# Reordering three attention stages of a three-block transformer kernel: the first recurrence chunk, the dilated pairs and the differential heads

### What is the reference?

```python
def rwkv7_scan(r, w, k, v, a, b):          # first block, 8 heads of 64
    def step(S, inp):
        r_t, w_t, k_t, v_t, a_t, b_t = inp
        sa = jnp.einsum('bhij,bhj->bhi', S, a_t)
        S = (S * w_t[:, :, None, :] + sa[..., None] * b_t[:, :, None, :]
             + v_t[..., None] * k_t[:, :, None, :])
        y = jnp.einsum('bhij,bhj->bhi', S, r_t)
        return S, y
...
    y = y + jnp.sum(r_h * k_h * r_k.astype(f32), -1, keepdims=True) * v_h      # the "bonus"

def diff_attention_group(q, k, v, ...):    # first block, 4 heads; per block of 128 queries:
        s = jnp.einsum('bqhcd,bkhcd->bhcqk', qi, kh) * scale
        s = jnp.where(mask, s, -jnp.inf)
        p = jax.nn.softmax(s, axis=-1)
        pd = p[:, :, 0] - lam * p[:, :, 1]
        return jnp.einsum('bhqk,bkhe->bqhe', pd, vh)
...
    o = o * lax.rsqrt(jnp.mean(o * o, -1, keepdims=True) + SUBLN_EPS) * subln_w.astype(f32)

def dilated_window_attention(q, k, v, window, dilation, slopes):   # second block, 3 groups of 16 heads
    ...
    lse = jax.nn.logsumexp(scores, axis=-1)
    p = jnp.exp(scores - lse[..., None])
    out = jnp.einsum('bnrhqk,bnkrhd->bnqrhd', p, vv)
```

### Which lines change?

Three orders of work change; no arithmetic does.

- Recurrence: the first chunk's preparation moves from the chunk stage into the stage before it. Its first four steps alternate with the four steps of unit 11 on all engines; the last two bonus sums follow, then the rest of the preparation, with VectorE's bonus products between its steps. The chunk buffers get an address range of their own earlier, the bonus sums go to other banks, and the clearing of the state comes earlier.
- Dilated pairs of the second and third group: 6 steps in place of 5 between the scores and the transposes of the weights.
- Differential heads: 2 steps in front of the scores, 2 behind the first, and in each of the four query blocks one step between the next scores and the wait for the weights and one behind the transposes: twelve in all. The head's norm (sum of squares, root, scaling, split) moves into the next head; for the last head it stays at the end. The sum's bank changes from 6 to 3, and the helper that precedes the root runs for heads 0 and 3 alone.

```diff
@@ pe_diff_attend
-        yield 3
+        yield 2
         pe.wait_ge(*s["moved"]("d", "q", head))
...
         scores(0)
+        if head:
+            self.pe_diff_sum(head - 1)
         yield 2
         for i in range(TT):
             if i + 1 < TT:
                 scores(i + 1)
+            yield 1
             pe.wait_ge(*s["weighed"]("d", head, i))
             self.transposes(self.bank[6], b["pd"], i + 1).then_inc(*s["turned"].mark("d", head, i))
             yield 1
...
-        yield 2
+        if head == 3:
+            yield 1
+            self.pe_diff_sum(head)
+
+    def pe_diff_sum(self, head):
+
+        pe, s = self.pe, self.s
         pe.wait_ge(*s["squared"]("d", head))
-        self.mm(self.bank[6][:], self.c("ones"), b["sq"][:]).then_inc(*s["summed"].mark("d", head))
+        self.mm(self.bank[3][:], self.c("ones"), self.da["sq"][:]).then_inc(*s["summed"].mark("d", head))
@@ act_diff_attend
+        yield 2
+        exps(0)
         if head:
-            self.act_diff_part(head - 1)
-        yield 3
-        exps(0)
+            self.act_diff_root(head - 1)
         yield 2
         for i in range(TT):
+            yield 1
             act.wait_ge(*s["turned"]("d", head, i))
...
+            if head and i == TT - 1:
+                self.act_diff_part(head - 1)
             yield 1
+        if head:
+            act.wait_ge(*s["dve_lo"]("d", head - 1))
         act.wait_ge(*s["mixed"]("d", head, TT - 1))
...
-        yield 2
-        self.act_log_and_exp()
+        if head == 3:
+            yield 1
+            self.act_diff_root(head)
+
+    def act_diff_root(self, head):
+        act, s = self.act, self.s
+        if head in (0, 3):
+            self.act_log_and_exp()
         act.wait_ge(*s["summed"]("d", head))
-        self.act_root(b["rstd"][:], self.bank[6][:], 1.0 / P, 1e-5, "d", head)
+        self.act_root(self.da["rstd"][:], self.bank[3][:], 1.0 / P, 1e-5, "d", head)
@@ dve_diff_attend
-        yield 3
+        yield 2
+        weights(0)
         if head:
-            self.dve_diff_rest(head - 1)
-        weights(0)
+            self.dve_diff_normed(head - 1)
         yield 2
         for i in range(TT):
+            yield 1
             if i + 1 < TT:
                 weights(i + 1)
+            if head and i == TT - 1:
+                self.dve_diff_rest(head - 1)
             yield 1
-        yield 2
+        if head == 3:
+            yield 1
+            self.dve_diff_normed(head)
@@ pe_rwkv
         for c in (0, 1):
-            head_sums("rk", c, s["dve_step"]("rk", c))
+            pe.wait_ge(*s["moved"]("gate", 2 + c))
+            head_sums("rk", c, s["dve_step"]("rk", c), 1 + 2 * c)
         run(9, 10)
+        pe.wait_ge(*s["rwkv_in"]())
+        pe.wait_ge(*s["dve_step"]("state"))
+        prepare, project = self.pe_prepare(0, 0), self.pe_shifted((11,))
+        for k in range(4):
+            next(prepare)
+            next(project)
         for c in (2, 3):
-            head_sums("rk", c, s["dve_step"]("rk", c))
-        run(11)
+            pe.wait_ge(*s["scaled"]("r", 8 + c))
+            head_sums("rk", c, s["dve_step"]("rk", c), 6 - 2 * c)
+        for _ in prepare:
+            pass
@@ dve_rwkv
-        run(10, 11)
+        dve.wait_ge(*step.latest())
+        dve.memset(self.ch["X"], 0.0).then_inc(*step.mark("state"))
+        run(10)
+        dve.wait_ge(*s["rwkv_in"]())
+        prepare, project = self.dve_prepare(0, 0), self.dve_shifted((11,))
+        for k in range(4):
+            next(prepare)
+            next(project)
+        next(prepare)
         self.dve_shift(11)
-        for c in range(4):
...
+        bonus(0)
+        bonus(1)
+        dve.wait_ge(*s["copied"]("r", 11))
+        for k in range(3):
+            next(prepare)
+        bonus(2)
+        next(prepare)
+        bonus(3)
+        for _ in prepare:
+            pass
@@ pe_prepare
             if n == 1:
                 pe.wait_ge(*s["moved"]("KT", ci))
+                if ci == 0:
+                    pe.wait_ge(*s["copied"]("r", 11))
                 self.product(B[5], v, ident).then_inc(*done("VT"))
@@ pe_dilated_attend, and the same line in act_dilated_attend and dve_dilated_attend
-            yield 3 if g == 0 else 5
+            yield 3 if g == 0 else 6
```

More of the change, by code:

```diff
@@ L429, in plan_memory @@
                     rw.update(new(st2, ED=[4, NCH, LC + 1], EG=[4, T]))
[L430 to L433, removed]
                 with ExitStack() as st2:
@@ L438, in plan_memory @@
                     self.ch = {name: by_head(buf[:]) if len(buf.shape) == 2 else tuple(by_head(buf[:, n, :]) for n in (0, 1)) for name, buf in b.items()}
+            rw["dif"], rw["tmp"] = self.mix[:, 0:2, :], self.mix[:, 2:4, :]
+            rw["lora"] = rw["AR"][:, 0, 0:3, :]
+            with ExitStack() as st1:
+                rw.update(new(st1, bonus=[4, T]))
                 with ExitStack() as st2:
@@ L1067, in weights, with dve_diff_normed @@
                 *s["weighed"].mark("d", head, i))
-        yield 3
+        yield 2
+        weights(0)
         if head:
-            self.dve_diff_rest(head - 1)
-        weights(0)
+            self.dve_diff_normed(head - 1)
         yield 2
         for i in range(TT):
+            yield 1
             if i + 1 < TT:
                 weights(i + 1)
+            if head and i == TT - 1:
+                self.dve_diff_rest(head - 1)
             yield 1
-        yield 2
+        if head == 3:
+            yield 1
+            self.dve_diff_normed(head)
+    def dve_diff_normed(self, head):
+        dve, s, b = self.dve, self.s, self.da
         dve.wait_ge(*s["rooted"]("d", head))
@@ L1158, in pe_rwkv, with head_sums @@
         run = lambda *units: together((), self.pe_shifted(units))
-        def head_sums(tag, c, ready):
+        def head_sums(tag, c, ready, bank):
             pe.wait_ge(*ready)
-            self.mm(self.bank[4 + c][:], self.c("headones"), b["tmp"][:, c % 2, :]).then_inc(*s["summed"].mark(tag, c))
+            self.mm(self.bank[bank][:], self.c("headones"), b["tmp"][:, c % 2, :]).then_inc(*s["summed"].mark(tag, c))
         run(4, 5, 6)
-        head_sums("kk", 0, s["squared"]("kk", 0))
+        head_sums("kk", 0, s["squared"]("kk", 0), 4)
         run(7)
-        head_sums("kk", 1, s["squared"]("kk", 1))
+        head_sums("kk", 1, s["squared"]("kk", 1), 5)
         for k in range(3):
@@ L1179, in pe_rwkv @@
         for c in (2, 3):
-            head_sums("kk", c, s["squared"]("kk", c))
+            head_sums("kk", c, s["squared"]("kk", c), 4 + c)
         for c in range(4):
@@ L1260, in act_rwkv @@
                 run(1)
-        run(2, 3, 8, 9, 10, 11)
+        run(2, 3, 8, 9, 10)
+        prepare, project = self.act_prepare(0, 0), self.act_shifted((11,))
+        for k in range(4):
[3 more added lines that the diff above has]
+            pass
         self.act_slot()
@@ L1292, in scaled, with bonus @@
                 *step.mark("inputs", c))
+        def bonus(c):
+            dve.wait_ge(*s["summed"]("rk", c))
+            dve.wait_ge(*s["copied"]("r", 8 + c))
+            dve.tensor_tensor(b["bonus"][:, c, :], self.bank[(1, 3, 2, 0)[c]][:], b["v"][:, c, :], ALU.mult).then_inc(*step.mark("bonus", c))
         self.dve_diff_rest(3)
@@ L1323, in dve_rwkv @@
         dve.tensor_copy(b["plast"][:], b["ED"][:, :, :, LC]).then_inc(*step.mark())
-        run(10, 11)
-        self.dve_shift(11)
-        for c in range(4):
-            dve.wait_ge(*s["summed"]("rk", c))
-            dve.wait_ge(*s["copied"]("r", 8 + c))
-            dve.tensor_tensor(b["bonus"][:, c, :], self.bank[4 + c][:], b["v"][:, c, :], ALU.mult).then_inc(*step.mark("bonus", c))
+        dve.wait_ge(*step.latest())
[3 more added lines that the diff above has]
+        prepare, project = self.dve_prepare(0, 0), self.dve_shifted((11,))
+        for k in range(4):
+            next(prepare)
+            next(project)
+        next(prepare)
+        self.dve_shift(11)
+        bonus(0)
[4 more added lines that the diff above has]
+        bonus(2)
+        next(prepare)
+        bonus(3)
+        for _ in prepare:
+            pass
     def passing(self, name):
@@ L1337, in pe_chunks @@
     def pe_chunks(self):
[L1338 to L1341, removed]
         pipeline(NCH, self.pe_step, self.pe_prepare)
     def act_chunks(self):
-        together((), self.act_prepare(0, 0))
         pipeline(NCH, self.act_step_of, self.act_prepare)
     def dve_chunks(self):
[L1349 to L1353, removed]
         pipeline(NCH, self.dve_step_of, self.dve_prepare)
```

### What did one profiled run look like?

How to read it: one execution, slowest core, us unless ns; L and a number is a source line. 1 busy time by engine, 2 the same in 40 slices (tenths; PEclk the granted TensorE clock), 3 DMA queues, 4 the chain that set the end, 5 groups by cost and what they waited for, 6 DMA issues and landing times.

```text
span 3028.0 us, 37705 instructions
## 1 busy us (share of the span) xinstructions
PE 2831.9 (94%) x15800; PEld 2257.1 (75%) x15800; DVE 1269.6 (42%) x2058; ACT 1062.8 (35%) x1615; POOL 1214.1 (40%) x1012
## 2 busy tenths in 40 slices
PE   7999978889989999899989999999989979999998
PEld 5888846669868888688868888878756646688886
DVE  3231053464453220556124433245335776456621
ACT  4222244542342222333233332223444334444422
POOL 5444532340144445455433333333443312455553
PEclk9999999999999999999999999999999989999999
DMA  3222311220012223222211122132221201122222
GB/s 139 98 98 81 101 54 48 74 70 4 18 68 98 98 86 96 96 95 93 100 49 63 63 104 72 63 111 72 88 84 56 66 21 56 56 98 98 93 88 84
DMA packets 39770, 234.57 MB, mean 77 GB/s; under 512 B 4264, under 2 KB 4520, under 8 KB 19120
## 3 DMA queue, kind: packets, MB, share of 16 engines
q1 hardware_dynamic: 37104, 224.66, 21.8%
q10 hardware_dynamic: 2496, 7.50, 0.8%
HBM read 227.86 MB, written 4.28 MB: 77 GB/s over the span
## 4 chain that ended last, share of the span: by engine, by line
PE 84%; DVE 9%; ACT 3%; POOL 2%; issue 1%; DMA 0%; SPq 0%; ACTq 0%; DVEq 0%; POOLq 0%
PE bank L343 82%; PE bank L361 2%; POOL slot_lo L329 1%; DVE h_lo L569 1%; DVE x L583 1%; ACT slot_hi L317 1%; POOL acc L1908 1%; DVE y L581 1%; DVE st L1056 0%; DVE S L2945 0%; ACT vT L864 0%; DVE S L2948 0%; DVE st L2950 0%; DMA slot<-in_wstream 0%; DVE qk L2465 0%
## 5 line engine op out<-in xcount | busy, mean ns | idle before, releaser
L329 POOL TENSOR_TENSOR slot_lo<-slot,slot_hi 128x512 fp32r<-128x512 f32 (+2 forms) x964 | 1150.1, 1224 | 1741.9 <-ACT slot_hi L317 1741.9
L343 PE MATMUL bank<-h_hi,slot_hi 128*128 128x512 f32 (+1 forms) x1544 | 628.7, 407 | 73.3 <-DVE h_lo L569 41.5
L317 ACT CAST slot_hi<-slot 128x1024 fp32r<-128x1024 f32 (+2 forms) x482 | 426.4, 934 | 526.3 <-PE bank L343 519.6
L343 PE MATMUL bank<-h_hi,slot_lo 128*128 128x512 f32 (+1 forms) x1544 | 610.9, 396 | 0.0
L343 PE MATMUL bank<-h_lo,slot_hi 128*128 128x512 f32 (+1 forms) x1544 | 610.6, 395 | 0.0
L343 PEld LDWEIGHTS bank<-h_hi,slot_hi 128*128 128x128 f32 (+1 forms) x1544 | 293.9, 190 | 163.9 <-issue 54.6
L343 PE MATMUL bank<-xs_hi,slot_hi 128*128 128x512 f32 x896 | 367.5, 410 | 13.1 <-DVE xs_lo L569 12.8
L343 PE MATMUL bank<-xs_hi,slot_lo 128*128 128x512 f32 x896 | 352.1, 393 | 0.0
L343 PE MATMUL bank<-xs_lo,slot_hi 128*128 128x512 f32 x896 | 350.8, 391 | 0.0
L343 PEld LDWEIGHTS bank<-h_hi,slot_lo 128*128 128x128 f32 (+1 forms) x1544 | 293.6, 190 | 65.4 <-issue 0.9
L343 PEld LDWEIGHTS bank<-h_lo,slot_hi 128*128 128x128 f32 (+1 forms) x1544 | 294.5, 191 | 61.8 <-issue 3.8
(11 more groups left out here) (429 smaller groups left out, 3407.2 us busy)
## 6 DMA issues: line engine op xcount, KB each, us to landing
slot<-in_wstream SPq DMA_DIRECT2D x159, 1024.0 KB, 4.9
slot<-in_wstream SPq DMA_DIRECT2D x48, 704.0 KB, 4.3
slot<-in_wstream SPq DMA_DIRECT2D x33, 512.0 KB, 3.7
group_natural<-O ACTq DMA_DIRECT2D x1, 2112.0 KB, 13.5
O<-group_natural ACTq DMA_DIRECT2D x4, 528.0 KB, 10.9
x<-in_x SPq DMA_DIRECT2D x2, 1024.0 KB, 10.0
skew<-bias_by_distance ACTq DMA_DIRECT2D x1, 2048.0 KB, 10.9
out_x<-x SPq DMA_DIRECT2D x2, 1024.0 KB, 4.4
```

The costliest lines, as they stand in the source:

```text
L317: act.copy(self.slot_hi[n % 2][:, half], self.slot[n % 2][:, half]).then_inc(*self.s["slot_hi"].mark(n, k))
L329: ins = pool.tensor_tensor(self.slot_lo[n % 2][:, piece], self.slot[n % 2][:, piece], self.slot_hi[n % 2][:, piece].bitcast(F32), ALU.subt ...
L343: return self.pe.matmul(out, w, rhs, start=start, stop=stop, skip_group_check=True)
```

### What were the times without the change?

| | |
|---|---|
| median of 3 runs | 3030.5 us (3030.11 to 3031.47) |
| the profiled execution's own time | 3029.28 us |
| its span in the profile | 3028.0 us |
| TensorE busy | 2831.9 us (94%) |
| VectorE, ScalarE, GpSimd busy | 1269.6, 1062.8, 1214.1 us |
| share of TensorE in the chain that ended last | 84% |
| mean granted TensorE clock over the span | 0.979 |
| a dense stretch, 1400 to 1500 us | TensorE busy 100.00 us with 443 matmuls |
| differential heads, 505 to 520 us | TensorE busy 9.28 of 15 us, clock 1.00 |
| differential heads, 520 to 535 us | TensorE busy 14.32 of 15 us, clock 0.89 |
| before the first chunk, 661 to 666 us | TensorE busy 0.10 of 5 us |
| first chunk's preparation, 666 to 682 us | TensorE busy 13.50 of 16 us, clock 0.83 |

### What was predicted before the run?

The prediction took TensorE to bound all three stages, holding 84% of the chain. Gains of 22 us (differential heads), 7 (dilated pairs) and 7 (first chunk) sum to 36 us, so 2994 us, range 2978 to 3010.

### What happened to the run time?

Faster: a run takes 0.99% less time than it did.

The changed kernel takes 3000.18 us (median of 4 runs, 2998.16 to 3003.51) against 3030.31 us before: 0.9901 of it, with a 95% interval of 0.9884 to 0.9919. The profiled execution has a span of 2998.9 us, 29.1 us less than before. TensorE is busy 2831.1 us, before 2831.9: no work went, gaps did.

What follows compares the result with a forecast made beforehand.

Steps and rivals of the forecast that it cites:

- Heads: Differential heads: two steps between successive scores cover most of both waits; a head takes 27 to 29 us, net gain 22.
- the 1.5: End of the differential heads: the last head's sum, now without steps in front of it, costs about 1.5 us.
- Dilated pairs: Dilated attention: a sixth step fills the transposes' waits of 0.64 us, gaining 0.45 us in each of 15 pairs, 7 us.
- First chunk: Recurrence: beside unit 11 the 5.2 us wait goes and the preparation's first four links are hidden, gaining 7 us.
- The clock: Differential heads: the clock, at 0.89 behind each gap, gives back about 4 us.
- The rival: Moved norms and masks delay TensorE on VectorE and ScalarE; heads keep 33.8 us, new waits cost about 10: 3040 us.

### Why the prediction came out 6 us low

The forecast was 2994 us: 22 us from the differential heads, 7 from the dilated pairs and 7 from the first chunk. The kernel took 3000.2 us against 3030.3 before, inside the range of 2978 to 3010, faster as forecast. The main cause is the one forecast, TensorE's gaps filled with projection steps: its waits for weights, exponentials and copied values fell from 38.1 to 12.2 us in all. But the terms were mis-sized: the pairs brought twice theirs and the chunk almost nothing, so that the sum came out near is in part luck.

- **Heads, forecast 22 us.** Right in mechanism, too high. With this part alone the kernel took 3015.2 us against 3031.9, 16.7 us less (10 to 20 by the interval); in the trace of the whole change the heads are 17.5 us shorter. What does it is the second projection step between successive scores: with that step taken out of the changed kernel, TensorE's waits for weights and exponentials were back at 14.0 and 8.7 us and the kernel took 3021.7 us. A head fell to 27.7 to 29.9 us, where 27 to 29 was estimated. The term that was mis-sized is what stays of the two waits: the forecast left 3 us of 23.3, and the trace has 9.6. Of the waits for the weights 8.5 us stayed, about 2.1 us in each of four heads, always at the last query block, whose chain on VectorE and ScalarE (maximum, two exponentials, weights) is the longest. Some 4 us of these 8.5, an estimate from the chain's rows, stand beside GpSimd: its remainder of a weight slot now runs beside that block's chain (444.15 to 449.54 us in the first head), and there a VectorE operation on 128x2 elements takes 1.17 to 1.18 us in three heads, 0.24 before, and in the last head one on 128x512 takes 1.46 us, 0.50 before. No run moved that remainder away, so this share is not shown by an experiment. The last head's sum costs 1.4 us in waiting, as the 1.5 said.

- **Dilated pairs, forecast 7 us.** Right in mechanism, half of the size. With the sixth step alone the kernel took 3016.8 us against 3031.9, 15.1 us less, and a pair fell from 22.35 to 21.42 us, 14 us in 15 pairs. The forecast counted 0.45 us of each wait of 0.64 us, without a reason for the rest. The wait went whole: 0.63 us. And the restart behind a wait costs too: the transposes took 0.66 us right behind it and 0.49 us in the flow, and the matmuls of a pair 0.11 us less. A wait of 0.64 us was worth 0.93.

- **First chunk, forecast 7 us.** Wrong. With this part alone the kernel took 3031.1 us against 3031.9, ratio 0.9996 (0.9987 to 1.0006), and in the whole change the stage gained 1.0 us. The step that failed is that the wait of 5.2 us goes. It was read from the row as a wait for the bonus and the clearing, both of which the change puts elsewhere. But the products of the chunk also need VectorE's scaling of the last quarter of their inputs. Before, that scaling ran beside unit 11; now unit 11 comes after the chunk's first products, and the scaling is no longer covered: TensorE waits 4.0 us for it. That scaling is so late because GpSimd computes a weight slot's remainder beside it: from the start of the scaling's products to the cleared state VectorE needs 7.04 us, and 2.72 us when the slot is cast later. With the slot late, the changed kernel took 2992.6 us, TensorE's wait was gone, and the stretch from the last weight remainder to the first pipelined chunk was 7.0 us shorter than before, the size that the forecast had. With the slot late and the old order the time was 3031.1 against 3031.6 us: the slowing was there before (the copy behind the scaling took 1.28 us, and 0.18 with the slot late), but unit 11 covered it.

- **The clock.** The forecast counted about 4 us back in the heads from fewer gaps. The mean granted clock there was 0.96 over 158.20 us before and 0.98 over 140.73 us after; taking the missing share as lost time gives 6.3 and 2.8 us, so 3.5 us back, an estimate from these rows. But behind the parts that were changed some of it was lost again: the stage behind the heads took 1.6 us more for the same matmuls, at 0.84 in place of 0.91, and the norm behind the dilated attention 1.5 us more, at 0.85 in place of 1.00. These two are 3.1 of the 4.3 us by which the parts of the trace, 33.4 us, exceed the 29.1 us by which the span shrank; the rest was not traced. In front of the chunk little came back: the first products still ran at 0.50, from 642.1 to 645 us where before it was from 666 to 671 us, and the first 8 us of the stage had 0.60 where before they had 0.79.

- **The rival.** The strongest way to the other side was that in-order VectorE and ScalarE would keep a head at its old length of 33.8 us and that new waits would cost 10 us. The heads did not keep it; in the chunk, however, it was VectorE's work in its own order, slowed by GpSimd, that ate the gain.

### What carries over to other kernels?

A wait's row names the last event, not the only one: before an order is changed to remove it, list what else the waiting instruction needs, and when each of these is ready by the trace. Work that is covered by a projection can be slow at no cost, and comes onto the path as soon as that projection is put somewhere else; the durations to plan with are those beside what will then run on the other engines: the scaling in front of the chunk took 7.04 us beside GpSimd's remainder and 2.72 us without. A short wait that returns every period is worth filling even with little work: here 0.64 us of wait was worth 0.93 us.

### What did the runs show of the hardware?

Some of VectorE's operations on operands in SBUF take longer while GpSimd subtracts two operands in SBUF. A 128x512 product of two of them took 0.69 us alone and 1.78 us beside GpSimd, and a copy of 128x32 elements, which reads one, 0.18 and 1.24 us: each lost about 1.06 to 1.09 us whatever its size. GpSimd lost too: its four subtractions took 6.53 us beside these products, and 5.14 us later, beside shorter VectorE operations that mostly read PSUM. VectorE's scaling that reads one of its operands from PSUM kept its time, 0.68 us, beside GpSimd's remainder of 622.12 to 628.69 us in the changed kernel:

```profile
625.79 1.75 DVE L1334 SCALAR_TENSOR_TENSOR AR<-AR,ED 128x512 f32<-128x512 f32 x1
627.47 0.68 DVE L1167 TENSOR_TENSOR raw<-bank,rstd 128x512 f32<-128x512 f32 x1
```

The Trainium skill, page "SBUF — State Buffer", section "Who interferes with whom", says that a VectorE instruction with two inputs in SBUF contends with a GpSimd instruction that reads SBUF, through ports that the two engines share and that are locked by one at a time; one with at most one input there, outside the two-port modes, doesn't contend. For the products and the scaling from PSUM the traces agree: a loss of 1.06 to 1.09 us, within the 1.29 us of one GpSimd subtraction (a quarter of 5.14 us), and no loss. The copy has one input in SBUF and lost 1.06 us; whether it ran in a two-port mode, no run here shows.

Behind the wait of 4.0 us TensorE came back at half clock (1.2 GHz): busy at 1.00 until 638.13 us, idle to 642.15 us, at 0.50 from 643 to 645 us and back at 1.00 from 646 us. Stretches of TensorE in the changed kernel, and then with the late slot (us, busy (instructions), granted clock, DMA):

```profile
637.00:642.10 5.10, 1.13 (x5) 1.00 0.00 0
643.00:644.00 1.00, 1.00 (x15) 0.50 0.61 229
```

```profile
638.50:642.00 3.50, 3.50 (x54) 1.00 0.02 5
```

In the first the chunk's first product of 16 matmuls took 1.97 us, in the second 1.09 us.
